# Filler multiplications on TensorE in eleven waits of a transformer block

### What is the reference?

```python
def reference(x, mem, ...):
    h = rmsnorm(x, norm_mix_pre)
    y = hybrid_mixer(h, w_in, ...)          # 8 heads of stick-breaking attention, RG-LRU, spatial gating, then @ w_out
    x = x + rmsnorm(y, norm_mix_post)
    h = rmsnorm(x, norm_xa_pre)
    y = memory_cross_attention(h, rmsnorm(mem, norm_mem), xa_w_q, xa_w_kv, xa_w_o)
    x = x + rmsnorm(y, norm_xa_post)
    h = rmsnorm(x, norm_ffn_pre)
    y = conv_gated_ffn(h, ffn_w_up, ffn_conv_w, ffn_conv_b, ffn_w_down)
    return x + rmsnorm(y, norm_ffn_post)

def conv_gated_ffn(h, w_up, conv_w, conv_b, w_down):
    z = causal_dwconv(h @ w_up, conv_w, conv_b)
    g, up = jnp.split(z, 2, axis=-1)
    return (jax.nn.gelu(g) * up) @ w_down
```

### What does the change do?

A helper multiplies the constant matrix `ones` by itself, 128 x 128 in float32, into a bank of PSUM that nothing reads at that moment. It is called in eleven places: three times ahead of the first projection, at the end of the own projections, after a part of the attention's second slot group, in three late slots of the attention, after the fold, after the first output unit, and at the head of and inside `first_three` (18 and 70 at its head, and 3 after each of the first four slices).

```diff
+def idle_products(nc, C, bank, n):
+
+    for _ in range(n):
+        nc.tensor.matmul(bank[:, 0:P], C["ones"][:, :], C["ones"][:, :], start=True, stop=True)
...
+                pe.wait_ge(made, 2)
+                idle_products(nc, C, PS[:, 7], 20)
+                pe.wait_ge(x_in[0], 16)
+                idle_products(nc, C, PS[:, 7], 14)
                 first = W.unit(pe, P)
+                idle_products(nc, C, PS[:, 7], 9)
...
                 part(6)
                 part(7)
+                idle_products(nc, C, PS[:, 2], 20)
...
+                def keep_going(g, n):
+
+                    pe.wait_ge(added, upto(g - 4))
+                    idle_products(nc, C, PS[:, 6 + g % 2], n)
...
+                FILLED = {(NC - 1, 0): 14, (NC - 1, 1): 19, (NC, 0): 18}
...
                         N.average(pe, take_bank(("a", c, 0)), c - 2)
+                    if (it, s) in FILLED:
+                        keep_going(g, FILLED[it, s])
...
                         project(part(g))
+                    if (it, s) == (0, 3):
+                        idle_products(nc, C, PS[:, 7], 9)
...
                         .then_inc(folded, 1)
+                idle_products(nc, C, PS[:, 6], 6)
...
                     if n == 0:
+                        idle_products(nc, C, PS[:, 7], 9)
                         pe.wait_ge(kv_lo, KU + MT * VG)
...
-                def first_three(J, W, bank, freed, again):
+                def first_three(J, W, bank, freed, again, n):
+                    idle_products(nc, C, again, n)
                     units = [W.unit(pe, P) for u in range(2)]
...
                         tile(1, k)
+                        if k < KD // 2:
+                            idle_products(nc, C, again, 3)
...
-                first_three(J1, W, query_bank, lambda: J1.freed(pe, KD), PS[:, 6])
+                first_three(J1, W, query_bank, lambda: J1.freed(pe, KD), PS[:, 6], 18)
...
-                first_three(J2, F, up_bank, lambda: J2.freed(pe, KD), PS[:, 7])
+                first_three(J2, F, up_bank, lambda: J2.freed(pe, KD), PS[:, 7], 70)
```

### What did one profiled run look like?

The page is one execution under the profiler, slowest core; times in us unless marked ns, Lnnn a source line. Parts: engine busy times, 40 slices in busy tenths (PEclk is TensorE's granted clock), DMA queues, the critical chain, the costliest instruction groups (busy, mean ns, idle before and its releaser), DMA issues. The chain is left out here.

```text
span 853.4 us, 17911 instructions; the slowest of 8 cores (852.0 to 853.4 us)
## 1 busy us (share of the span) xinstructions
PE 774.7 (91%) x5678; PEld 727.6 (85%) x5678; DVE 571.4 (67%) x952; ACT 489.3 (57%) x904; POOL 336.6 (39%) x393
## 2 busy tenths in 40 slices
PE   4998899999999999999888798898859999999993
PEld 4997798889889897988777698797849899999993
DVE  5649367778877878788868676666545755666332
ACT  5684264757657584847676554555445666666330
POOL 0167352645445262726233100010204788887002
PEclk9999799999999999999999999899988999999997
DMA  8764201002010101011132275422444455576401
GB/s 252 223 150 98 76 1 50 2 13 65 1 50 2 51 1 51 2 50 32 45 100 90 86 202 171 123 77 74 127 146 148 158 190 191 180 222 222 150 2 50
DMA packets 33290, 83.67 MB, mean 98 GB/s; under 512 B 3488, under 2 KB 16928, under 8 KB 33200
## 3 DMA queue, kind: packets, MB, share of 16 engines
q1 hardware_dynamic: 32112, 81.47, 31.2%
q0 software_dynamic: 1088, 1.06, 0.7%
HBM read 79.36 MB, written 2.11 MB: 95 GB/s over the span
## 5 line engine op out<-in xcount | busy, mean ns | idle before, releaser
L171 PE MATMUL PS<-blk_h_hi,all_res_whi 128*128 128x258 f32 x480 | 141.4, 295 | 18.0 <-DVE all_res_wlo L150 10.3
L173 PE MATMUL PS<-blk_h_hi,all_res_wlo 128*128 128x258 f32 x480 | 138.7, 289 | 0.0
L172 PE MATMUL PS<-blk_h_lo,all_res_whi 128*128 128x258 f32 x480 | 138.7, 289 | 0.0
L1236 DVE TENSOR_TENSOR_SCAN sb_stick<-sb_leave,sb_start 128x514 f32<-128x514 f32 (+1 forms) x71 | 93.0, 1310 | 28.3 <-ACT sb_leave L1143 24.3
L171 PEld LDWEIGHTS PS<-blk_h_hi,all_res_whi 128*128 128x128 f32 x480 | 94.3, 196 | 20.7 <-issue 20.6
L172 PEld LDWEIGHTS PS<-blk_h_lo,all_res_whi 128*128 128x128 f32 x480 | 94.7, 197 | 0.2
L1047 POOL COPY sb_left<-sb_stick 128x2 f32<-128x2 f32 (+1 forms) x71 | 13.1, 184 | 206.9 <-DVE sb_stick L1236 206.9
L173 PEld LDWEIGHTS PS<-blk_h_hi,all_res_wlo 128*128 128x128 f32 x480 | 94.3, 197 | 0.0
L143 ACT ACTIVATE all_res_whi<-all_res_raw 128x1024 fp32r<-128x1024 f32 (+1 forms) x64 | 69.4, 1086 | 30.2 <-PE PS L173 29.7
L171 PE MATMUL PS<-all_h_h,all_res_kw_hi 128*128 128x256 f32 x256 | 74.7, 292 | 1.9 <-ACT sb_u L1093 1.2
L173 PE MATMUL PS<-all_h_h,all_res_kw_lo 128*128 128x256 f32 x256 | 72.4, 283 | 0.0
(11 more groups left out here) (334 smaller groups left out, 2593.9 us busy)
## 6 DMA issues: line engine op xcount, KB each, us to landing
all_res_raw_ffn<-w_up SPq DMA_DIRECT2D x26, 512.0 KB, 4.4
all_res_raw<-w_up SPq DMA_DIRECT2D x18, 512.0 KB, 4.4
all_res_raw<-w_kv SPq DMA_DIRECT2D x16, 512.0 KB, 4.3
all_x_x<-xT SPq DMA_DIRECT2D x7, 1024.0 KB, 7.4
all_res_raw_ffn<-w_down SPq DMA_DIRECT2D x10, 704.0 KB, 5.3
all_res_raw<-w_down SPq DMA_DIRECT2D x6, 704.0 KB, 5.6
all_res_raw<-w_out SPq DMA_DIRECT2D x8, 512.0 KB, 4.3
all_res_raw<-w_q SPq DMA_DIRECT2D x8, 512.0 KB, 3.8
```

The source lines that it names most:

```text
L171: nc.tensor.matmul(out, wh, xh, start=start, stop=False)
L172: nc.tensor.matmul(out, wh, xl, start=False, stop=False)
L173: return nc.tensor.matmul(out, wl, xh, start=False, stop=stop)
L1236: nc.vector.tensor_tensor_scan(flat(stick[:, g % 2]), flat(leave[:, g % 2]), flat(start), 1.0, ALU.mult, ALU.add)\
```

### How long did it take before?

| what | value |
|---|---|
| time, median of 3 runs | 859.76 us (858.43 to 861.46) |
| the profiled execution's own time | 854.9 us |
| its span, slowest core | 853.4 us |
| TensorE multiplications busy | 774.7 us, 91% |
| VectorE, ScalarE, GpSimd busy | 571.4, 489.3, 336.6 us |
| granted TensorE clock, mean of each core | 0.966 to 0.970 |
| TensorE busy in 103 to 107 us, multiplications, granted clock | 3.74 us, 21, 0.61 |
| the same in 417 to 421 | 4.00 us, 12, 0.61 |
| the same in 430 to 434 | 3.30 us, 16, 0.57 |
| the same in 519 to 523 | 4.00 us, 23, 0.57 |
| the same in 547 to 557 | 8.62 us, 40, 0.52 |
| the same in 639.5 to 645.5 | 5.77 us, 27, 0.51 |
| the same in 816 to 828 | 12.00 us, 101, 1.00 |

### What was predicted before the run?

TensorE, busy for 91% of the span, was taken to run at half speed after long waits, losing 19 us; filling them gains 12 us at best, 8 us after later waits take back a third: 852 us, range 846.5 to 858 us.

### Did it help?

Slower: a run takes 2.1% more time than it did.

The changed kernel takes 877.26 us (875.59 to 879.51), the kernel before 859.19 us; the ratio is 1.0214, with an interval of 1.0196 to 1.0233. It is 18 us slower, where 7.8 us faster was forecast.

What follows compares the result with a forecast made beforehand.

Steps and rivals of the forecast that it cites:

- the price of a filling product: All fills: four products of this size take 0.63 us, so an estimated 0.12 us each at full speed.
- The fill ahead of the feed-forward part: Ahead of the feed-forward part: 70 products take 8.4 us, inside the wait of 9.58 us.
- The three late fills of the attention: Late attention: fills stand in TensorE's waits and keep its clock up; at 417 and 430 us about 1 of 3 us kept.
- The rival named in the forecast: Clock falls all the same, half-speed fills of 0.21 us outlast waits, delay real work: about 863 us; slower by over 0.3%: 0.05.
- 12 us at best: Whole kernel: sum of the gains kept at all places, less 1.1 us for unhidden fills, before later waits take back a third.
- 8 us in the end: Whole kernel: gain left after waits for VectorE, ScalarE and weights take back about a third of 12 us.
- 1.1 us were forecast: At the start: the nine fills behind the first weight unit are not hidden and cost 1.1 us.
- the 2.0 us gained there: At the start: half speed costs 17 multiplications, 2.0 us, which the fills should win back.
- the 2.6 us forecast there: After the first block: half of 5.3 us, 2.6 us, lost to half speed and to be won back.
- six multiplications of real work and three fills: Both slice loops: about 1.1 us a slice at full speed against VectorE's 1.26 us; 3.5 of 7.1 us kept.
- about 1.5 us were counted: Behind the fold, at 491.5 us: one of five stretches said to lose 1.3 to 1.7 us each to the low clock.
- the five short stretches: Stretches at 103, 417, 430, 491.5 and 519 us: low clock loses about 7.5 us together.

### Why was the prediction wrong?

**What failed first was the price of a filling product.** It was put at 0.12 us at full clock, read from four transposes that together take 0.63 us. But a transpose is one multiplication in the profile, and a float32 product with the constant is two. In the changed kernel the fill of 19 products is 38 multiplications and holds TensorE for 4.2 us, and that of 70 is 140 and holds it for 15.6 us, which is 0.22 us each at full clock. Products of the same constant show the same pairs in the kernel before, one call at 258 columns:

```profile
523.23 0.60 PE L1483 MATMUL PS<-blk_sq,ones 128*128 128x258 f32 x2
```

This row could have been read, and a row of another operation was taken. The Trainium skill, page "TensorE: Matmul & The Clock Gate", section "Terms", says of the transpose mode that it makes float32 four times faster; the traces agree that a transpose is the cheaper one, but by a factor of two, 0.12 against 0.22 us, and the measurement decides.

**The fill ahead of the feed-forward part was therefore not hidden.** The forecast had 70 products end after 8.4 us, inside a wait of 9.58 us. They took 15.6 us and ended 5.0 us after the last weight unit was ready. The experiments are compared by mean spans, over the cores with a mean granted clock of 0.96 or more. With 35 products instead of 70 this was 863.5 us, against 868.6 us for the changed kernel.

**The three late fills of the attention were taken to fill waits, and they follow them.** Each has a wait of its own ahead of it, for the sum that frees the bank it writes. The forecast read the counts in the diff and not what that wait is released by. In the changed kernel TensorE idles for 3.59, 1.77 and 4.08 us until VectorE has made the sum, then the fill takes 4.8, 4.5 and 7.1 us, the first and the last in part at half clock, and only then comes real work. With the waits kept and no products behind them, the mean span was 859.6 us, and with neither 858.9 us; with both, 868.6 us. So it is the length of the fill that costs, and the wait ahead of it makes that it is paid in full.

**The main cause, then:** four of the fills outlast what they were to fill. Leaving out the three late fills of the attention and halving the one of 70 took the changed kernel from 886.6 to 868.9 us on one chip, and its mean span from 868.6 to 852.3 us, where the kernel before has 851.4 us. This is 16.3 of the 17.2 us lost there. In the traces of the result the means of the eight cores fell back by 4.6, 1.5, 6.4 and 6.2 us around these four places.

**The rival named in the forecast was near.** It said that fills outlast their waits and delay real work, and gave it 863 us; but it took a fallen clock to be what makes them slow. The clock was low at two of the four places: the first and the third late fill of the attention ran at a granted clock of 0.50 at first, behind 3.59 and 4.08 us of idle time. At 0.22 us a product they would have held TensorE for 3.1 and 4.0 us, and they held it for 4.5 and 6.9 us, so half clock added about 4 us. But the other two, the 19 and the 70 products, ran at full clock, and by their doubled price alone the 70 ended 5.0 us late. The rival had the overrun right, and put down to the clock what the price of a product does for the greater part.

**The clock did stay up behind the fills, and little time came of it.** From 12 to 17 us core 4 makes 45 multiplications instead of 25 (some 16 of the 45 are fills), and the first 4 us behind the fold run at 1.00, where 0.57 had been granted. But 12 us at best were forecast, and 8 us in the end. With the three late fills left out and about half the products in the other eight places, the mean span was 848.8 us against 851.6 us, 2.8 us gained (six spans); of the two traced cores among them, core 4 gained 7.6 us at the last multiplication and core 5 4.0 us. The traces show four things that take from the gain. The fills at the start put the first real multiplication 2.2 us later (1.1 us were forecast), which eats the 2.0 us gained there. The 20 products at the end of the first block put real work 5.8 us after the start of the fill, where the wait had been 3.7 us, which eats most of the 2.6 us forecast there; with 10 products it is 3.8 us. In the slice loops the six multiplications of real work and three fills need 1.4 us a slice, not 1.1, and VectorE delivers one in 1.26 us: the loop ahead of the feed-forward part took 11.4 us at full clock and 11.3 us before, and 9.6 us with one fill a slice. And the losses were read on core 4 and are not those of all cores: behind the fold, where core 4 has 0.57 and about 1.5 us were counted, cores 1, 2 and 7 of the kernel before have a granted clock of 1.00 from 491 to 496 us. How the shares add up was not isolated. (The sum of the losses was a little off as well: by the clocks of the table the five short stretches give 7.9 us and not 7.5, and the one at 547 us 4.1 and not 4.3, which changes nothing in the outcome.)

**A part is not explained by length.** On the chip of the result cores 0 to 3 of the changed kernel came to the last multiplication 17.3 us later than in the kernel before, and cores 4 to 7 20.5 us. On cores 4 to 7 the granted clock is 0.81 to 0.92 in busy stretches at 24 to 36, 522 to 534 and 780 to 816 us; cores 0 to 3 have 0.92 to 0.95 in the first and the last of them. No core of the kernel before is below 0.98 there in its traced execution. That puts, as an estimate, some 3 us on the lower clock of cores 4 to 7. The traces show that it came with the change on that chip; whether the fills bring it about was not isolated, as on the other two chips the kernel before has cores of a mean granted clock below 0.95 too.

### What carries over to other kernels?

Price a filling instruction from rows of that same operation, type and operands, and multiply the count by the number of records that one call leaves. Then set its end against the moment when the awaited result is ready, and look at what releases any wait that stands ahead of the fill: a fill behind a semaphore that comes last is not hidden, however short it is. Fill a little less than the wait, and count on part of what the clocks promise, since the engine that feeds the loop soon becomes its limit. Read a loss of clock on every core before you count it: it can be there on one core and not on the next.

### What did the runs show of the hardware?

**The same wait costs the clock on one core and not on another.** The last transposes of the attention wait for GpSimd for 3.13 or 3.14 us on every core of the kernel before. On cores 4, 5 and 6 the clock stays at 1.00 behind this wait, and on the other five it falls to 0.50, all in one execution. Cores 2 and 6 even leave it at the same moment of their spans. Core 2, its timeline and a window:

```profile
474.26 1.08 PE L1380 MATMUL PS<-ident,sb_take 128*128 128x128 f32 x4 [3.14 <-POOL sb_take L1051]
...
474.26:478.26 4.00, 4.00 (x18) 0.50 0.23 42
```

Core 6:

```profile
474.26 0.63 PE L1380 MATMUL PS<-ident,sb_take 128*128 128x128 f32 x4 [3.14 <-POOL sb_take L1051]
...
474.26:478.26 4.00, 3.68 (x30) 1.00 0.21 51
```

With the three late fills left out and 35 products in place of 70 the same wait is 3.13 to 3.15 us long, on another chip, and all eight cores lose the clock. In cross attention a wait of 2.13 us costs core 1 of the kernel before the clock (0.50 in the next 2 us), and the other seven cores keep 1.00.

**Where the loss is long at one wait, the next has none.** Cores 1, 2 and 7 of the kernel before, at half clock for at least 4 us behind the wait above, have 1.00 from 491 to 496 us, behind the fold; cores 4, 5 and 6, which lost nothing at the wait, have 0.66, 0.66 and 0.75 there. Cores 0 and 3, which ran at half clock for a shorter time, lose at the fold as well, 0.66 and 0.71. Core 2 comes to the table load behind the fold 2.1 us after core 6 (490.99 against 488.92 us), and to the next table load 0.3 us before it (564.17 against 564.45 us). So a loss read on one core is not that of the kernel, and a gain at one wait need not last. What decides it, and whether filling one wait hands the loss to the next, was not isolated.

**A third level of the clock, held while TensorE is busy.** On the third chip the changed kernel's core 0 has a granted clock of 0.81 from 528 to 576 us, where TensorE is busy for 47.9 of the 48 us. So do cores 0, 1, 4 and 5 of the kernel with the late fills left out and 35 products in place of 70; the rows are its core 0, and core 2 has 1.00 in the first two of these windows:

```profile
528.00:552.00 24.00, 23.90 (x167) 0.81 0.35 111
552.00:576.00 24.00, 24.00 (x172) 0.81 0.24 74
...
780.00:816.00 36.00, 36.00 (x299) 1.00 0.65 203
```

Core 2 fits 194 multiplications into the first of these windows, and core 0 fits 167. In that execution cores 0, 1, 4 and 5 took 865.1 to 865.7 us and cores 2, 3, 6 and 7 took 851.0 to 854.7 us. The Trainium skill, page "TensorE: Matmul & The Clock Gate", section "Seeing it yourself", names a peak-current limiter that takes a whole die to 13/16 of the clock, 0.81. The trace agrees with the level, but here two of the four cores of each die had it and the other two did not, and the measurement decides. That the limiter is what acts here, no run shows.
